# Laying the high and low parts of the normed input side by side for each feature tile

## The edit

The order of `xs` becomes feature tile, then part and token tile, then token: for each feature tile its low and high parts are one run of 512 columns (low 0, low 1, high 0, high 1), and the high parts alone one run of 256. The start of `xs` moves from 64 bytes below a multiple of 512 bytes onto that multiple; what lies behind stays where it was. Readers and writers that saw one token tile's 1024 floats as a single run now see tiles of 128 floats, 512 apart. The raw memory rows land in `PTs` in place of `xs`. Counts of instructions, columns and bytes, and the order of the work, stay the same.

```diff
-        sb("before_xs", [P, LINE - SHIFT])
-        low_high, low_high_r = two_names("xs", [P, 2 * NT, D])
-        sb("after_xs", [P, SHIFT])
+        sb("before_xs", [P, LINE])
+        low_high, low_high_r = two_names("xs", [P, KD, 2 * NT, P])
...
-        xs, xs_r = low_high[:, 0:NT, :], low_high_r[:, 0:NT, :]
-        hH_buffer = low_high_r[:, NT:2 * NT, :].rearrange("p i n -> p (i n)")
+        xs = [low_high[:, :, i, :] for i in range(NT)]
...
-        h_both = low_high_r[:, :, :].rearrange("p c (k t) -> p c k t", k=KD)
-        hH = parts(hH_buffer)
-        hL = parts(xs_r[:, :, :].rearrange("p i n -> p (i n)"))
-        h_whole = parts(xs[:, :, :].rearrange("p i n -> p (i n)"))
+        h_both = low_high_r
+        hH = low_high_r[:, :, NT:2 * NT, :].rearrange("p k i t -> p i k t")
+        hL = low_high_r[:, :, 0:NT, :].rearrange("p k i t -> p i k t")
+        h_whole = low_high[:, :, 0:NT, :].rearrange("p k i t -> p i k t")
...
-                      hH_buffer[:, 0:UNIT], hH_buffer[:, UNIT:2 * UNIT], None, None, None,
+                      even_pieces[:, 0:4, :], even_pieces[:, 4:KD, :], None, None, None,
...
-            sp.dma_start(xs[:, :, :], mem_in).then_inc(mem_here, 16)
+            sp.dma_start(mem_rows, mem_in).then_inc(mem_here, 16)
...
-                    mm(to, unit.high[:, kk * P:(kk + 1) * P], h_both[:, :, kk, :], kk == 0, False)
+                    mm(to, unit.high[:, kk * P:(kk + 1) * P], h_both[:, kk, :, :], kk == 0, False)
...
-                dve.tensor_scalar(xs[:, i, 0:512], source[:, i, 0:512], rstd[:, i:i + 1], None, ALU.mult)\
-                    .then_inc(xs_left, 1)
-                dve.tensor_scalar(xs[:, i, 512:D], source[:, i, 512:D], rstd[:, i:i + 1], None, ALU.mult)\
-                    .then_inc(xs_ready, 1)
+                for half, signal in enumerate((xs_left, xs_ready)):
+                    dve.tensor_scalar(halves_of(xs[i])[half], by_tile(source[:, i, half * 512:(half + 1) * 512]),
+                                      rstd[:, i:i + 1], None, ALU.mult).then_inc(signal, 1)
```

More of the change, by code:

```diff
@@ L62 @@
 CHUNK, SLOTS = 3072, 4
-LINE, LEAD, SHIFT = 128, 96, 16
+LINE, LEAD = 128, 96
 ACT_OWN, DVE_OWN = 26, 116
@@ L479, in __init__, with like_high, half_rows @@
                     self.low = held_lows[at]
+            def like_high(self, ap):
+                return like(ap, self.high)
+            def half_rows(self, half):
+                cols = slice(half * 512, (half + 1) * 512)
+                high = self.high[:, cols] if len(self.high.shape) == 2 else self.high[:, 2 * half:2 * half + 2, :]
+                return high, like(self.low[:, cols], self.high)
         def next_unit():
@@ L491, in high_part @@
             eng.wait_ge(h_room, unit.room)
-            eng.activation(unit.high, unit.raw, ACT.Copy).then_inc(h_ready, 1)
+            eng.activation(unit.high, unit.like_high(unit.raw), ACT.Copy).then_inc(h_ready, 1)
         def low_part(eng, u, it=0):
@@ L497, in low_part @@
             eng.wait_ge(h_ready, unit.count)
-            eng.tensor_tensor(unit.low, unit.raw, unit.high.bitcast(F32), ALU.subtract).then_inc(l_ready, 1)
+            eng.tensor_tensor(unit.like_high(unit.low), unit.like_high(unit.raw), unit.high.bitcast(F32), ALU.subtract)\
+                .then_inc(l_ready, 1)
         def parts_made(f, t, it=0):
@@ L547, in build, with halves_of, by_tile @@
         ident = C("ident")
-        xs, xs_r = low_high[:, 0:NT, :], low_high_r[:, 0:NT, :]
-        hH_buffer = low_high_r[:, NT:2 * NT, :].rearrange("p i n -> p (i n)")
+        lh_flat = low_high_r[:, :, :, :].rearrange("p k c t -> p (k c t)")
+        def halves_of(ap):
+            return [ap[:, 4 * half:4 * half + 4, :] for half in range(2)]
+        def by_tile(ap):
+            return ap.rearrange("p (k t) -> p k t", t=P)
+        xs = [low_high[:, :, i, :] for i in range(NT)]
         small = sb("small", [P, 96])
@@ L561, in build @@
         PTflat = PTs[:, :, :].rearrange("p u n -> p (u n)")
+        mem_rows = PTflat[:, 0:NT * D].rearrange("p (i n) -> p i n", i=NT)
         junk = Sflat[:, 0:D]
@@ L641, in build @@
         highs = [H_ring[:, s * UNIT:(s + 1) * UNIT] for s in range(HIGHS)]
-        def parts(ap):
-            return ap.rearrange("p (i k t) -> p i k t", i=NT, k=KD)
-        h_both = low_high_r[:, :, :].rearrange("p c (k t) -> p c k t", k=KD)
-        hH = parts(hH_buffer)
-        hL = parts(xs_r[:, :, :].rearrange("p i n -> p (i n)"))
-        h_whole = parts(xs[:, :, :].rearrange("p i n -> p (i n)"))
+        h_both = low_high_r
+        hH = low_high_r[:, :, NT:2 * NT, :].rearrange("p k i t -> p i k t")
+        hL = low_high_r[:, :, 0:NT, :].rearrange("p k i t -> p i k t")
+        h_whole = low_high[:, :, 0:NT, :].rearrange("p k i t -> p i k t")
         hmH = region_r[:, at_h:at_h + KD * SEQ].rearrange("p (k t) -> p k t", k=KD)
@@ L673, in build @@
         evenL = tiles_of(region_r[:, 12 * SEQ:24 * SEQ], 12)
+        even_pieces = low_high_r[:, :, NT:2 * NT, :].rearrange("p k c t -> p k (c t)")
         even_highs = [region_r[:, at_xtok:at_xtok + UNIT], region_r[:, at_xtok + UNIT:at_xtok + 2 * UNIT],
-                      hH_buffer[:, 0:UNIT], hH_buffer[:, UNIT:2 * UNIT], None, None, None,
+                      even_pieces[:, 0:4, :], even_pieces[:, 4:KD, :], None, None, None,
                       region_r[:, at_yt:at_yt + UNIT], region_r[:, at_yt + UNIT:at_yt + 2 * UNIT]]
@@ L684, in build @@
         y_whole = region[:, at_y:at_y + 12 * SEQ].rearrange("p (k t) -> p k t", k=12)
-        branch_highs = [buffer[:, half * UNIT:(half + 1) * UNIT]
-                        for buffer in (hH_buffer, xs_r[:, :, :].rearrange("p i n -> p (i n)")) for half in range(2)]
+        branch_highs = [lh_flat[:, n * UNIT:(n + 1) * UNIT] for n in range(PLACES)]
         Y_GROUPS = [(0, 4), (8, 12), (4, 5), (5, 6), (6, 7), (7, 8)]
@@ L785, in prob_tiles @@
         def prob_tiles(kind, s, b):
-            p = scores_of(kind, s)
             if kind == "mem":
@@ L793, in prob_tiles, with scores_of, like @@
                 at = [b * 384 + n * P for n in range(3)]
-            return [p[:, a:a + P] for a in at]
-        def scores_of(kind, s):
+            return [scores_of(kind, s, a, a + P) for a in at]
+        def scores_of(kind, s, a, b):
             n = s % SCORE_BUFFERS
-            if kind == "dil":
-                return (Sb[:, 0], Sb[:, 1], xs[:, :, :].rearrange("p i n -> p (i n)")[:, 0:1152])[n]
-            return Sflat[:, n * 768:(n + 1) * 768]
+            if kind != "dil":
+                return Sflat[:, n * 768 + a:n * 768 + b]
+            if n < 2:
+                return Sb[:, n, a:b]
+            tile, first = (0, a) if b <= 384 else (1, a - 384)
+            tiles = xs[tile][:, first // P:(first + b - a) // P, :]
+            return tiles[:, 0, :] if b - a == P else tiles
+        def like(ap, other):
+            return ap if len(other.shape) == 2 else ap.rearrange("p (k t) -> p k t", t=other.shape[2])
         def out_half(unit):
@@ L920, in norm @@
                             f = 4 * half + kk
-                            turn(job.bank[:, kk * P:(kk + 1) * P], xs[:, i, f * P:(f + 1) * P],
+                            turn(job.bank[:, kk * P:(kk + 1) * P], xs[i][:, f, :],
                                  job.full if kk == 3 else None)
@@ L1478, in project_rows @@
                         job.wait_empty(pe)
-                    products(job.bank, [h[:, i * P:(i + 1) * P] for h in parts(n)],
-                             [w[:, half * 512:(half + 1) * 512] for w in (unit.high, unit.low)],
+                    rows = unit.half_rows(half)
+                    products(like(job.bank, rows[0]), [h[:, i * P:(i + 1) * P] for h in parts(n)], rows,
                              n == 0, n == k - 1, job.full if n == k - 1 else None)
@@ L1578, in _ @@
             for kk in range(KD):
-                mm(to, unit.high[:, kk * SSD_H:(kk + 1) * SSD_H], h_both[:, :, kk, :], kk == 0, False)
+                mm(to, unit.high[:, kk * SSD_H:(kk + 1) * SSD_H], h_both[:, kk, :, :], kk == 0, False)
             pe.wait_ge(l_ready, unit.count)
@@ L1927, in exps @@
                     for n, ((a, b), c) in enumerate(todo):
-                        p = scores_of(kind, s)[:, a:b]
+                        p = scores_of(kind, s, a, b)
                         ins = act_.activation(p, p, ACT.Exp, bias=nmx[:, s % 2, c:c + 1],
@@ L2101, in _ @@
             act_.wait_ge(mem_here, 16)
-            norm(0, xs)
+            norm(0, mem_rows)
             act_.activation(small[:, 14:15], eps, ACT.Copy).then_inc(h_room, HIGHS - 1)
@@ L2369, in post_step @@
                     dve.wait_ge(post_left, n)
-                    dve.tensor_tensor(xs[:, i, 0:512], left.bank, gpost[:, slot, 0:512], ALU.mult).then_inc(left.free, 1)
+                    dve.tensor_tensor(halves_of(xs[i])[0], by_tile(left.bank), by_tile(gpost[:, slot, 0:512]), ALU.mult).then_inc(left.free, 1)
                 elif step == 1:
```

(18 more changed lines are left out.)

## The program it belongs to

```python
for l in range(DEPTH):                       # DEPTH = 2
    h = rms_norm(x, ffn1_norm_pre[l])
    x = x + 0.5 * rms_norm(swiglu(h, ffn1_w_in[l], ffn1_w_out[l]), ffn1_norm_post[l])
    h = rms_norm(x, mix_norm_pre[l])
    y = token_mixer(h, mem, cos, sin, ...)   # w_mix_in: 1024 x 6424
    x = x + rms_norm(y, mix_norm_post[l])
    h = rms_norm(x, ffn2_norm_pre[l])
    x = x + 0.5 * rms_norm(swiglu(h, ffn2_w_in[l], ffn2_w_out[l]), ffn2_norm_post[l])

def swiglu(h, w_in, w_out):                  # 1024 x 5632, then 2816 x 1024
    a, b = jnp.split(h @ w_in, 2, axis=-1)
    return (jax.nn.silu(a) * b) @ w_out
```

## The kernel as it stood

| | before |
|---|---|
| median of 3 runs | 1758.61 us |
| lowest, highest | 1755.34, 1759.29 us |
| span of the profiled execution | 1758.1 us |
| TensorE matmul busy | 1716.8 us (98%), 10554 matmuls |
| VectorE busy | 1260.4 us (72%) |
| ScalarE busy | 964.7 us (55%) |
| granted TensorE clock | 9 of 9 tenths in all 40 slices |

### One profiled run, no edit

One profiled execution on the slowest core, in us unless ns is written; L12 is line 12 of the kernel. 1 busy time (PEld: TensorE's weight loads), 2 busy tenths in 40 slices (PEclk: granted clock), 3 DMA queues, 4 the chain that ended last, 5 costly groups with the idle time before them and its releaser, 6 DMA issues. The chain is left out here.

```text
span 1758.1 us, 28519 instructions
## 1 busy us (share of the span) xinstructions
PE 1716.8 (98%) x10554; PEld 1488.9 (85%) x10554; DVE 1260.4 (72%) x2362; ACT 964.7 (55%) x1630; POOL 22.7 (1%) x21
## 2 busy tenths in 40 slices
PE   7999999999999999999999999999999999899998
PEld 6888899998888888888899988788889878767887
DVE  6666777567876667666876577766687896886775
ACT  5444554665554446444645565544556556563474
POOL 1000000000000000000000000000000000000000
PEclk9999999999999999999999999999999999999999
DMA  8545554634555454554556435454554544203531
GB/s 314 187 179 198 196 192 180 240 132 185 188 191 191 179 215 159 197 193 179 208 196 231 159 130 200 165 211 179 190 201 169 194 156 167 108 1 144 203 121 60
DMA packets 29906, 311.66 MB, mean 177 GB/s; under 512 B 3312, under 2 KB 3696, under 8 KB 4848
## 3 DMA queue, kind: packets, MB, share of 16 engines
q1 hardware_dynamic: 28944, 307.18, 47.0%
q0 software_dynamic: 864, 3.15, 0.5%
HBM read 309.26 MB, written 1.05 MB: 176 GB/s over the span
## 5 line engine op out<-in xcount | busy, mean ns | idle before, releaser
L492 ACT ACTIVATE region_r<-ring 128x1024 fp32r<-128x1024 f32 x505 | 525.0, 1054 | 358.0 <-PE psum L890 333.1
L498 DVE TENSOR_TENSOR ring_r<-ring,region_r 128x1024 fp32r<-128x1024 f32 x496 | 592.5, 1220 | 130.2 <-ACT region_r L492 125.0
L890 PE MATMUL psum<-xs_r,region_r 128*128 128x256 f32 (+2 forms) x3160 | 582.3, 332 | 3.0 <-ACT region_r L492 1.3
L890 PEld LDWEIGHTS psum<-xs_r,region_r 128*128 128x128 f32 (+1 forms) x3160 | 468.5, 189 | 65.7 <-issue 7.4
L890 PE MATMUL psum<-region_r 128*128 128x512 f32 (+3 forms) x1056 | 330.7, 381 | 0.0
L890 PE MATMUL psum<-xs_r,ring_r 128*128 128x256 f32 x2344 | 317.7, 278 | 0.0
L890 PEld LDWEIGHTS psum<-xs_r,ring_r 128*128 128x128 f32 x2344 | 304.1, 188 | 15.8
L890 PE MATMUL psum<-region_r,xs_r 128*128 128x512 f32 (+2 forms) x1056 | 270.1, 349 | 6.1 <-DVE region L2730 3.0
L890 PEld LDWEIGHTS psum<-region_r 128*128 128x128 f32 (+2 forms) x1056 | 193.1, 185 | 36.2 <-DVE region_r L2410 0.6
L890 PEld LDWEIGHTS psum<-region_r,xs_r 128*128 128x128 f32 x1056 | 182.5, 188 | 35.6 <-ACT xs_r L1831 4.6
L890 PE MATMUL psum<-ring_r,region_r 128*128 128x512 f32 (+1 forms) x472 | 169.4, 375 | 0.0
(11 more groups left out here) (252 smaller groups left out, 1561.3 us busy)
## 6 DMA issues: line engine op xcount, KB each, us to landing
ring<-in_weights SPq DMA_DIRECT2D x192, 1536.0 KB, 6.3
gpost<-in_posts POOLq DMA_DIRECT2D x6, 512.0 KB, 4.2
cst<-in_const SPq DMA_DIRECT2D x1, 1213.0 KB, 22.9
xs<-in_mem SPq DMA_DIRECT2D x1, 1024.0 KB, 5.6
x<-in_x SPq DMA_DIRECT2D x1, 1024.0 KB, 8.0
out<-x SPq DMA_DIRECT2D x2, 512.0 KB, 2.6
pars<-in_par SPq DMA_DIRECT2D x1, 368.0 KB, 6.1
p<-in_par SPq DMA_DIRECT2D x1, 206.0 KB, 22.8
```

Of the source, the lines that this page charges most:

```text
L492: eng.activation(unit.high, unit.raw, ACT.Copy).then_inc(h_ready, 1)
L498: eng.tensor_tensor(unit.low, unit.raw, unit.high.bitcast(F32), ALU.subtract).then_inc(l_ready, 1)
L890: ins = pe.matmul(bank, lhsT, rhs, start=start, stop=stop)
```

## Expected

The prediction took TensorE to bound the kernel almost everywhere and summed 1758.6 - 9.0 (wide matmuls) + 1.0 (VectorE and ScalarE) to about 1750.5 us, range 1746 to 1757 us.

## Measured

The edit cost 0.9% of the run time.

The changed kernel takes 1773.93 us (median of 4 runs, 1772.67 to 1775.13) against 1758.67 us before (1755.34 to 1759.29): a ratio of 1.009, with a 95% interval from 1.0078 to 1.0102. It is slower by 15.3 us. The profiled execution took 1772.67 us, with a span of 1770.8 us, against a span of 1758.1 us before; so the traces show 12.7 us of the difference. The trace of the changed kernel is that of its fastest run, 1.3 us under its median.

A forecast was written before the change was run, and what follows sets the result against it.

The forecast's parts named there:

- What bounds the kernel: Whole kernel: TensorE bounds it almost everywhere, busy 98% of the span, so time follows a matmul's cost from start to start.
- The surplus of the wide matmuls: 512-column matmuls: four runs cost 6 to 7 ns too much each, from jumps between far runs or runs beginning off grid.
- its own second sum, by pairs: Eight wide plus eight 256-column matmuls take 2.78 us, against 2.72 us as 24 narrow ones; 170 x 0.06 gives 10.2 us.
- The size of the gain: Over 1360 wide matmuls: 8.5 us by the single cost, 10.2 us by the pairs; 9.0 us in the sum.
- The matmuls of 256 columns already stream at the lower rate, and gain nothing.: 256-column matmuls: 227.5 ns for 512 columns before the change, taken as unaffected, with no term in the sum.
- The other engines: VectorE and ScalarE on `xs` in runs of 128: about 0.5 us, plus perhaps 0.5 us where VectorE sets the pace.
- the 14.0 us of waits: TensorE's waits that end at VectorE or ScalarE work on `xs`; a few per cent on it costs about 0.5 us.
- The way to the other side: Matmuls reading `xs`: on-grid clashes with other engines cost 2 ns or more each, 12 us against 9, 1762 us; slower: 0.07.

## Review

### Why the prediction was wrong

The prediction said 1750.5 us, faster, and the kernel takes 1773.93 us against 1758.67.

**The cause.** The start of `xs` moved by 64 bytes, from 448 bytes past a multiple of 512 (the old start) onto the multiple (the new start), on which the weights lie too. That makes a matmul of 512 streamed columns cheaper (233 to 227 ns from start to start) and one of 256 columns dearer (114 to 120 ns). The latter are three times as many: they lost 16.7 us and the former gained 6.0, on an engine that is busy 98% of the time, and the kernel became slower by 0.9%. The new order itself is worth nothing that could be measured. Shown by the two halves of the change alone: with the old order and the new start the kernel took 1772.82 us, ratio 1.0076; with the new order and the old start 1759.0 us, ratio 1.0007 (0.9997 to 1.0017).

**What bounds the kernel: right.** The prediction took TensorE to be the limit nearly everywhere. TensorE is busy 98% of both spans, its idle time hardly moved (41.3 and 40.3 us), and the time went where the cost of a matmul went.

**The surplus of the wide matmuls: there as read, with the cause left open.** The prediction read 6 to 7 ns too much in each wide matmul, whose 512 moving columns lay before in four runs far apart; its own second sum, by pairs, has 7.5. It put them down to the jumps between them or to runs that begin off the multiple of 512 bytes, without telling the two apart. The surplus is gone, 234 to 226 ns. But with four far runs and the new start it is gone as well, and with one run and the old start it is still there. The jumps cost nothing. The start is the cause, and only against weights that lie on the multiple: with weights and moving operand both 448 bytes past it, a kernel of matmuls alone took 227 ns.

**The size of the gain: over-sized.** 8.5 to 10.2 us were expected over the 1360 wide matmuls, and they gave 346.3 - 340.3 = 6.0 us. Behind narrow matmuls they take some of their eight to reach the lower cost: with TensorE alone eight of them took 1.84 us there, and in the changed kernel eight that follow other matmuls of 512 columns took 1.81 us.

**The step that failed: "The matmuls of 256 columns already stream at the lower rate, and gain nothing."** Their 114 ns, or 0.444 ns for a column, were taken for a rate that the change could not touch, and their term in the sum was nothing. But that rate was itself an effect of the old start, which was dear for 512 columns and cheap for 256. With the start moved, the 4320 matmuls of 256 columns that stream `xs` took 16.7 us more (10.8 with weights from the ring, 5.3 from the region, 0.6 from `act`), 3.9 ns each. They are more than three times as many as the wide ones, so the loss outweighs the 6.0 us. It was most in those tiles of the mixer's input product, 24 such matmuls each, that the old start had at 113 ns: 2.72 us before and 2.88 us after.

It was not as much everywhere. A group of sixteen of the kernel before, and the next one:

```profile
285.97 2.23 PE L890 MATMUL psum<-xs_r,region_r 128*128 128x256 f32 x16
288.04 1.11 PE L890 MATMUL psum<-xs_r,ring_r 128*128 128x256 f32 x8
288.99 2.05 PE L890 MATMUL psum<-xs_r,region_r 128*128 128x256 f32 x16
290.87 1.10 PE L890 MATMUL psum<-xs_r,ring_r 128*128 128x256 f32 x8
```

The first matmul of these sixteen stands behind float32 matmuls of another kind, and the second begins only 0.31 us after it, as a narrower window of the same timeline shows:

```profile
286.28 0.87 PE L890 MATMUL psum<-xs_r,region_r 128*128 128x256 f32 x6
```

The other fifteen take 288.04 - 286.28 = 1.76 us, 117 ns each, and the next sixteen 290.87 - 288.99 = 1.88 us, 118 ns each. The same matmuls after the change:

```profile
288.37 2.26 PE L913 MATMUL psum<-xs_r,region_r 128*128 128x256 f32 x16
290.46 1.12 PE L913 MATMUL psum<-xs_r,ring_r 128*128 128x256 f32 x8
291.42 2.08 PE L913 MATMUL psum<-xs_r,region_r 128*128 128x256 f32 x16
293.34 1.12 PE L913 MATMUL psum<-xs_r,ring_r 128*128 128x256 f32 x8
```

These take 2.09 us with the slow first one, and then 1.92 us, 120 ns each. So at the old start the matmuls of 256 columns ran at either 113 or 118 ns, in one kernel and at one layout. By the median distance within a group, of the 124 groups of sixteen that stream `xs` (the 1792 with weights from the region and the 192 from `act`) 64 ran at 113 or 114 ns before, 58 at 118, and 2, at 961 and 968 us with the clock at 1.2 GHz, at 213. After the change all 124 ran at 120. So 64 groups lost 6.5 ns a matmul, 6.7 us, 58 lost 2 ns, 1.9 us, and the two slow ones gained about 3.0 us: 5.6 us together, against 5.3 + 0.6 us measured, where 6.7 ns for each of the 1984 would be 13 us. What settles a group at 113 or at 118 ns is not shown.

**The other engines: small, and over-sized.** The prediction set 1.0 us against the gain for VectorE and ScalarE, which write and read `xs` in runs of 128. VectorE's busy time is 1260.4 us before and 1260.2 us after, and ScalarE's copies of 512 columns into `xs` take 632 ns in both. TensorE's waits on VectorE's first writes of `xs` rose from 11.5 to 12.2 us, but with the new order at the old start they were 11.3 us, so the runs of 128 are not what raised them. Of the 14.0 us of waits that the prediction counted here, 12.8 are on writes of `xs`.

**The way to the other side: right in place, wrong in reason.** The prediction had named as its strongest rival that the new start would cost every matmul that reads `xs` 2 ns or more, 12 us in all, by the accesses of other engines, and put the end at 1762 us. The start is the cause and the kernel did end on that side. But the wide matmuls gained, the narrow ones lost more, and it does not come from the accesses of other engines. With no other engine at work, matmuls of 256 columns cost 120 ns with the moving operand and the weights both at a multiple of 512 bytes, 114 ns with the moving operand 448 bytes past it, and 120 ns with both there. A whole mixer tile of 24 took 2.72 us and 2.88 us with TensorE alone, as in the kernels.

What remains: of the 15.3 us between the medians the spans of the two traces show 12.7. The four groups that stream `xs` make 10.7 us of them, and the lower granted clock between 1500 and 1600 us (0.95 against 0.98), with the higher one between 900 and 1000 us, about 2. The traced run of the changed kernel is its fastest, with a mean granted clock of 0.996; two of the other three had 0.994 and took 1774.95 and 1775.13 us. Whether the change or chance set the clock lower is not shown.

### What to carry to other kernels

Take a layout change apart into its order and its start before you reason on either, and time each alone: here the order, which all the work was for, was worth nothing, and the move by 64 bytes beside it made all the difference. A pad in a tuned kernel that looks arbitrary may hold a balance between kinds of matmul, and has to be priced over all that read the tile, not over the kind that the change is about. A low cost per column in one kind of matmul is no floor that a change cannot touch: it was measured at one start, so compare the same width at another. And where the first matmul of a group stands behind another kind, read the cost of the others without it.

### What the runs showed of the hardware

- For fp32r matmuls of 128 rows with new 128 x 128 weights each, the distance from start to start depends on where both operands start. With both on a multiple of 512 bytes, or both 448 bytes past one, it is 120 ns for 256 columns and 227 ns for 512; with one of the two 448 bytes past and the other on it, 113 or 114 ns and 233 ns. What is cheap for one width is dear for the other. Moving operands 64 to 384 bytes past, with the weights on the multiple, gave 118 to 120 ns and (64 and 256 bytes) 229 and 227 ns.
- Nothing but TensorE at work is needed for that. The Trainium skill (TensorE: Matmul & The Clock Gate, Step-by-step: what each phase is for) says that TensorE has two independent read ports, and that loading the next weights does not steal read bandwidth from the running matmul. Here moving the weights alone by 448 bytes took 256 columns from 120 to 113 ns and 512 columns from 227 to 233 ns, and moving both brought 120 and 227 ns back. So the cost does depend on where the one operand lies while the other stays; the measurement decides. What couples the two is not shown.
- The Trainium skill (TensorE: Matmul & The Clock Gate, Wait — 56ns, not 53.3ns?) has columns over 2.4 GHz and about 2.5 ns as the warm distance of successive matmuls, in a part that looks at bf16. An estimate by that is 215.8 ns for 512 columns and 109.2 ns for 256. The fp32r matmuls here took 227 and 113 ns in the mean of their best blocks, at a full granted clock.
- Four runs of 128 columns 4096 bytes apart stream as fast as one run of 512: 340.3 us for the 1360 wide matmuls in both orders at one start, 346.3 us in both at the other. The Trainium skill (Advanced Engine Details and Errata, SBUF Cachelines) says that reads are at full rate while successive ones hit the same line of 16 bytes. By that rule runs of 512 bytes should lose nothing, and the traces agree.
- The cost is not settled by one matmul's operands alone: at the same addresses of both, the 256-column matmuls of the feed-forward tiles took 114 ns with the low parts, which only the 512-column matmuls before them read, off the multiple of 512 bytes and 117.5 ns with the low parts on it. In the kernel before, with all operands at the same places modulo 512 bytes, 64 of 124 groups of sixteen ran at 113 or 114 ns and 58 at 118 ns. With TensorE alone a block of 256-column matmuls with the moving operand at 448 bytes also began at 118 to 124 ns and came down to 113 within its first six.
